# A scaled transpose in place of scale-then-transpose: softmax normalisation on one Trainium2 core

## The chip, the cores and the metric

The kernel runs on one core of one Trainium2 chip. The metric is the device time of one execution in microseconds. PE is TensorE, DVE is VectorE, ACT is ScalarE, POOL is GpSimd and SP is SyncE. Everything is float32.

## The reference, cut to what matters

The program runs two transformer blocks of two layers each on 256 tokens of width 1024. Every attention in it has the same ending: exponentials `p`, a row sum, a division, and a product with the values.

```python
def masked_softmax(s, mask):
    ...
    p = jnp.exp(s - m)
    return p / jnp.maximum(jnp.sum(p, axis=-1, keepdims=True), 1e-30)
...
o_slc = jnp.einsum('bgrqk,bgqkd->bqgrd', masked_softmax(s, smask), vg)
...
p = jax.nn.softmax(s, axis=-1).astype(v.dtype)
return jnp.einsum('bhqk,bkhv->bqhv', p, v)
```

Three mixers use it: NSA (two softmaxes per head, over "selected" and over "window" keys, each with a gate), DSA (16 heads) and MLA (4 heads of width 192). MLA runs three times: on the context stream of layer 0 (256 keys), and on the main stream of layers 0 and 1 (512 keys).

## The kernel before, in words

Each engine has one program of its own, and semaphores join them. The five attentions share one pipeline, written once for each engine as a function `attention`. Its work is cut into **units**. A unit is one block of 128 queries (`qt` is 0 or 1) and two or four heads, in two halves `g`. NSA and DSA have 8 units each. With `qt` = 0 a unit sees 128 keys (a **narrow** unit), with `qt` = 1 it sees 256 (a **wide** unit), and `nsa_units` and `dsa_units` list the four narrow ones first. In both, each half holds two softmaxes (`segs` = 2) side by side. The three MLA stages have 4 units each, with one softmax per half (`segs` = 1); their key count does not depend on `qt`.

A unit goes through these steps:

1. PE, `S`: scores into two PSUM banks (line 647, the helper `mm`).
2. DVE, `largest` (line 2002): mask, scale and row maximum.
3. ACT (line 1566): exponentials from PSUM into the SBUF tile `pr`, with their sums.
4. DVE, `invert` (lines 1989 to 1994): clamp, reciprocal and, in NSA, the gate.
5. POOL (line 1830): for each half and each softmax, `pr` is multiplied in place by its column of `inverses`. The instruction is as wide as the softmax's keys: 128, 256 or 512 elements per partition.
6. PE, `turn` (line 658): `nc.tensor.transpose` of every 128x128 block of `pr` against `ident`, into bank 2 or 3. Before each half it waits for `probs_ready`, which POOL raises. A narrow unit has 4 blocks, a wide one 8; an MLA unit has 4 on the context stream and 8 on the main stream. That makes 48 + 48 + 16 + 32 + 32 = 176 turns.
7. ACT (line 1556) and DVE (line 2017) copy the banks to `pt`, one half each.
8. PE, `V`: the product with the values. ACT copies its result to `yT` (lines 1641, 1673 and 1749).

PE's own order is written out in the loop: `S(i)`, the turns of unit i-2, `V(i-3)`. In NSA, `V` begins with four small products for the compressed keys, whose stationary operand has 15 rows. After each attention PE goes straight on to the output projection.

All waits are in program order on each engine. DMA loads of weights are issued by SP when a ring slot is released by the matmuls that read it, and no load waits for a step of the attention itself. In the trace's tile names, `scr` is the scratch area that holds `pr`, `pt` and the other activations, `tab` holds `ident`, and `small` holds `inverses`.

Of the kernel before, what the change touches and what calls it, by code (L numbers as in the profile page):

```python
# [22 lines left out]
ALU = mybir.AluOpType  # L23
X = mybir.AxisListType.X

P = 128
D = 1024
DC = D // P
T = 256
NT = T // P  # L30
# [132 lines left out]
def program(nc, A):  # L163
    ctx = ExitStack()
    with ctx:
# [23 lines left out]
        SCR = 22528  # L189
        scr = sb("scr", SCR)  # L190
        banks = [ctx.enter_context(nc.psum_tensor(f"bank{i}", [P, 512], F32)) for i in range(8)]
# [7 lines left out]
        ident = tab[:, C_IDENT - C_CAUSAL:C_IDENT - C_CAUSAL + P]  # L199
# [49 lines left out]
        for k, key in enumerate(pieces):  # L249
# [3 lines left out]
            i = min(usable, key=lambda i: (freed[i], i))  # L253
# [45 lines left out]
        inverse_ready, probs_ready, turned = sem("inverse_ready"), sem("probs_ready"), sem("turned")  # L299
# [39 lines left out]
        a0 = Arena(2304)  # L339
# [21 lines left out]
        pr = a0.take(2, 2, 512)  # L361
        pt = a0.take(2, 2, 512)

        a1 = Arena(2304)
# [10 lines left out]
        pr1 = a1.take(2, 2, 512)  # L375
        pt1 = a1.take(2, 2, 512)
# [13 lines left out]
        a2 = Arena(2304)  # L390
# [14 lines left out]
        pr2 = a2.take(2, 2, 512)  # L405
        pt2 = a2.take(2, 2, 512)
# [5 lines left out]
        qTn = a2.take(MH, T)  # L412
        qTr = a2.take(2, T)
        wsT = a2.take(512)
        sgu_gain = brow[:, 0:256]
        sgu_bias = brow[:, 256:512].rearrange("p (c q) -> p c q", c=2)

# [203 lines left out]


        def nsa_units():
            return [(qt, c) for qt in range(NT) for c in range(4)]

        def dsa_units():
            return [(qt, cp) for qt in range(NT) for cp in range(4)]

        def mla_units():
            return [(qt, c) for qt in range(NT) for c in range(MH // 2)]  # L630
# [4 lines left out]
        inverses = small[:, 248:256].rearrange("p (u g s) -> p u g s", u=2, g=2)  # L635
# [3 lines left out]
        def _(pe):  # L639
# [16 lines left out]
            def turn(out, in_, signal=None):  # L656
                k = in_.shape[0]
                ins = nc.tensor.transpose(out, in_, ident[0:k, 0:k])  # L658
                if signal is not None:
                    ins.then_inc(signal, 1)  # L660
                return ins
# [247 lines left out]
                n["gu"] += FC  # L909
                settle()  # L910

            def attention(N, S, V, n_blocks, pt_, pr_):

                u0 = n["unit"]
                pe.wait_ge(dve_read, n["dve"])
                pe.wait_ge(act_read, n["act"])
                if n["turned"] > n["columns_read"]:
                    pe.wait_ge(ada_read, n["turned"])
                    n["columns_read"] = n["turned"]
                for i in range(N + 3):  # L920
                    if i < N:
                        u = u0 + i
                        if u >= 2:
                            pe.wait_ge(exp_done, 2 * (u - 1))
                        S(i, banks[4 + u % 2 * 2:6 + u % 2 * 2])
                    if 2 <= i < N + 2:
                        u = u0 + i - 2
                        nb = n_blocks(i - 2)
                        for g in range(2):
                            pe.wait_ge(probs_ready, 2 * u + g + 1)  # L930
                            if u:
                                pe.wait_ge(turned_copied[g], u)
                            for b in range(nb):
                                turn(banks[2 + g][:, b * P:(b + 1) * P], pr_[:, u % 2, g, b * P:(b + 1) * P],
                                     turned if b == nb - 1 else None)
                    if i >= 3:
                        u = u0 + i - 3
                        for copied in turned_copied:
                            pe.wait_ge(copied, u + 1)
                        if u >= 2:  # L940
                            pe.wait_ge(mixed_copied, u - 1)
                        V(i - 3, banks[u % 2], pt_[:, u % 2])
                n["unit"] += N
                for copied in turned_copied:
                    pe.wait_ge(copied, n["unit"])
# [11 lines left out]
            b = bank_for_dve()  # L957
# [11 lines left out]
            b = bank_for_dve()  # L969
# [7 lines left out]
            for m in range(LC):  # L977
                b = bank_for_dve()
# [3 lines left out]
            for m in range(LC):  # L982
                b = bank_for_act()
# [3 lines left out]
            for m in range(4):  # L987
                b = bank_for_act()
# [3 lines left out]
            for m in range(2):  # L992
                b = bank_for_dve()
# [3 lines left out]
            b = bank_for_act()  # L997
            to_T(b[:, 0:T], w, 256, P, signal=pe_to_act)
            b = bank_for_act()
# [4 lines left out]
            b = bank_for_act()  # L1004
            to_T(b[:, 0:T], w, 0, P, signal=pe_to_act)
            b = bank_for_act()
            for t in range(NT):
                to_tok(b[:, t * P:(t + 1) * P], w, 128, P, t, signal=pe_to_act if t else None)
            b = bank_for_act()
# [5 lines left out]
            for m in range(LC):  # L1015
                b = bank_for_act()
                from_dve()
                for i in range(2):
                    for h in range(2):
# [3 lines left out]
                           signal=pe_to_act if i and h else None)  # L1023

            b = bank_for_act()
# [10 lines left out]
            b = bank_for_dve()  # L1036
            for g in range(2):
                mm(b[g * HD:(g + 1) * HD, 0:NBLK], w2[:, 0, :], h1[:, 0, g, :])
            for j in range(4):
                for g in range(2):  # L1040
                    mm(b[32 * j:32 * j + NBLK, 64 + g * HD:64 + (g + 1) * HD],
                       h1[:, 1, g, :], w2[:, 1, :],
                       signal=pe_to_dve if j == 3 and g else None)
# [4 lines left out]
            for t in range(NT):  # L1048
                for g in range(2):
                    b = bank_for_dve()  # L1050
                    mm(b[:, 0:P], ident, cmp_mask[:, t, 0:P], start=True, stop=False)
                    for c in range(4):
                        mm(b[:, c * 32:c * 32 + NBLK], q0[g * HD:(g + 1) * HD, c, t * P:(t + 1) * P],
                           kc[g * HD:(g + 1) * HD, 0:NBLK], start=False, stop=True,
                           signal=pe_to_dve if c == 3 else None)
            for t in range(NT):
                b = bank_for_dve()
# [6 lines left out]
            units = nsa_units()  # L1064
# [22 lines left out]
                               signal=mixed_done if last and g else None)  # L1087

            ada_pieces(ADA_AT["lru"])
            attention(len(units), S, V, lambda i: 2 * (units[i][0] + 1), pt, pr)  # L1090
            mixed()
            out_proj([("out", 0, 0), ("out", 0, 1)], yT, hT)
            settle()
# [5 lines left out]
            b = bank_for_act()  # L1099
            to_T(b[:, 0:T], w, 0, P, signal=pe_to_act)  # L1100
            b = bank_for_dve()
            for t in range(NT):
                to_tok(b[:, t * P:(t + 1) * P], w, 128, P, t, signal=pe_to_dve if t else None)
            for m in range(4):
                b = bank_for_act() if m % 2 else bank_for_dve()
# [5 lines left out]
            b = bank_for_dve()  # L1111
            to_T_halves(b[:, 0:T], (w3, w3), (256, 256), pe_to_dve)
            b = bank_for_dve()
# [7 lines left out]
            for m in range(8):  # L1121
                for j in (2 * m, 2 * m + 1) if m < 4 else ():
                    t, g, mp = j // 4, j // 2 % 2, j % 2
# [29 lines left out]
                               ptu[:, g, (s * nb + k) * P:(s * nb + k + 1) * P], start=(k == 0), stop=last,  # L1153
                               signal=mixed_done if last and s and g else None)

            attention(len(units1), S1, V1, lambda i: 2 * (units1[i][0] + 1), pt1, pr1)
            mixed()
            out_proj([("out", 1, 0), ("out", 1, 1)], yT, hT)
            settle()
# [3 lines left out]
            def mixers(layer, stream):  # L1163
# [151 lines left out]
                from_dve()  # L1315
                release()
                release()
                attention(len(units2), S2, V2, lambda i: nk // P, pt2, pr2)
                mixed()
                out_proj([("out2", layer, 0), ("out2", layer, 1)], yT)  # L1320
                settle()
# [496 lines left out]
        @block.gpsimd  # L1818
        def _(pool):
            n = {"unit": 0}  # L1820

            def attention(N, segs, pr_, nb_of):
                for i in range(N):
                    u = n["unit"] + i
                    nk = nb_of(i) * P // segs
                    for g in range(2):
                        pool.wait_ge(inverse_ready, 2 * u + g + 1)
                        for s in range(segs):
                            p_ = pr_[:, u % 2, g, s * nk:(s + 1) * nk]
                            ins = nc.gpsimd.tensor_scalar(p_, p_, inverses[:, u % 2, g, s:s + 1], None, ALU.mult)  # L1830
                        ins.then_inc(probs_ready, 1)
                n["unit"] += N

            units, units1, units2 = nsa_units(), dsa_units(), mla_units()
            attention(len(units), 2, pr, lambda i: 2 * (units[i][0] + 1))
            attention(len(units1), 2, pr1, lambda i: 2 * (units1[i][0] + 1))
            for keys_ in (T, 2 * T, 2 * T):
                attention(len(units2), 1, pr2, lambda i: keys_ // P)


        @block.vector
# [660 lines left out]
```

## Time and profile before

| | |
|---|---|
| median of 3 runs | 1844.52 us (1841.97 to 1847.85) |
| the profiled execution, its own time | 1843.93 us |
| its span, first to last instruction | 1842.1 us |
| PE busy | 1614.7 us (88%) |
| DVE, ACT, POOL busy | 714.0, 325.1, 79.9 us |
| mean granted TensorE clock | 0.931 of full |

The profiled execution's time is 1.8 us above its span. A share of busy time is a mean over stages with different limits, so each of the five attentions is read in a window of its own. They lie at 170 to 204 us (NSA), 563 to 594 (DSA), 956 to 970 (MLA, context), 1074 to 1097 and 1538 to 1561 (MLA, main stream, layers 0 and 1). "Clock" is the granted TensorE clock: 1.00 is the 2.4 GHz level and 0.50 the 1.2 GHz level.

### The profile page before, as it was taken

The page shows a single profiled execution, that of the slowest core. Times are in us where ns is not written, and L with a number is a line of the kernel's source. Part 1 is how long each engine was busy: PE and PEld are TensorE (multiplying, and loading weights), DVE is VectorE, ACT ScalarE, POOL GpSimd, SP SyncE. Part 2 cuts the span into 40 slices and gives each one's busy share as a digit, 9 for nine tenths or more (in the row PEclk, how much of TensorE's full clock was granted, in tenths as well). Part 3 has the DMA queues.
Part 4 walks back from the last instruction along what each step waited for, and adds up shares of the span by engine and source line. Part 5 has one row for each costly group of instructions (what it writes and reads, how often), then busy time and mean ns, then how long its engine had stood idle before and what let it go on. Part 6 is the DMA issues. An engine that isn't in the chain of part 4 may idle for free.

```text
span 1842.1 us, 22406 instructions
## 1 busy us (share of the span) xinstructions
PE 1614.7 (88%) x9499; PEld 1166.8 (63%) x9499; DVE 714.0 (39%) x1633; ACT 325.1 (18%) x774; POOL 79.9 (4%) x92
## 2 busy tenths in 40 slices
PE   6998999999998999999788987799998698876565
PEld 4774778888765788888667766645444485732122
DVE  2223367777235388775342243201204414310002
ACT  3032310000215100001231222211001323200000
POOL 0001300000005000000010020000000002000000
PEclk8986999999999999999899997699999799888888
DMA  9637469886842666784442325099997332579997
GB/s 362 209 132 247 162 244 357 320 320 224 263 136 93 228 227 215 289 315 149 136 147 83 137 92 228 28 410 408 409 409 282 115 138 92 228 289 409 409 409 284
DMA packets 168535, 443.69 MB, mean 241 GB/s; under 512 B 7754, under 2 KB 21236, under 8 KB 168436
## 3 DMA queue, kind: packets, MB, share of 16 engines
q1 hardware_dynamic: 168068, 442.13, 64.5%
q8 instruction: 75, 1.23, 0.3%
q14 instruction: 24, 0.20, 0.0%
q10 hardware_dynamic: 368, 0.13, 0.0%
HBM read 441.20 MB, written 1.05 MB: 240 GB/s over the span
## 4 chain that ended last, share of the span: by engine, by line
PE 67%; DMA 9%; DVE 7%; issue 3%; ACT 2%; POOL 2%; PEld 1%; PEldq 0%; ACTq 0%; SPq 0%; DVEq 0%
PE bank L647 65%; DMA ring<-in_w_gate 3%; DMA ring<-in_w_up 3%; POOL scr L1830 2%; PE bank L658 2%; DMA scr<-in_w_gate 1%; DMA scr<-in_w_up 1%; DMA ring<-in_w_down 1%; DVE scr L1878 1%; PEld bank L647 1%; DVE scr L1886 1%; DVE xT L2403 1%; DVE scr L2278 0%; DVE ctxT L2403 0%; DVE scr L2363 0%
## 5 line engine op out<-in xcount | busy, mean ns | idle before, releaser
L647 PE MATMUL bank<-hT,ring 128*128 128x256 f32 (+1 forms) x2576 | 514.5, 390 | 22.6 <-ACT hT L1511 21.0
L647 PEld LDWEIGHTS bank<-hT,ring 128*128 128x128 f32 (+1 forms) x2576 | 418.7, 182 | 115.8 <-issue 37.7
L647 PE MATMUL bank<-scr,ring 128*128 128x256 f32 (+3 forms) x1604 | 351.9, 380 | 14.4 <-DVEq L2246 5.8
L647 PEld LDWEIGHTS bank<-scr,ring 128*128 128x128 f32 (+2 forms) x1604 | 291.0, 190 | 65.0 <-issue 17.6
L1944 DVE SCALAR_TENSOR_TENSOR scr<-scr,csil 128x512 f32<-128x512 f32 x420 | 291.0, 749 | 3.2
L647 PE MATMUL bank<-scr 128*32 128x512 f32 (+8 forms) x1760 | 254.0, 469 | 39.3 <-DMA scr<-in_w_up 9.8
L647 PE MATMUL bank<-ring,scr 128*32 128x512 f32 (+2 forms) x1664 | 209.1, 618 | 50.2 <-DMA ring<-in_w_up 19.7
L647 PEld LDWEIGHTS bank<-scr 128*32 128x32 f32 (+4 forms) x1760 | 150.7, 160 | 140.3 <-issue 83.4
L647 PEld LDWEIGHTS bank<-ring,scr 128*32 128x32 f32 (+2 forms) x1664 | 69.3, 117 | 181.2 <-issue 112.9
L1830 POOL TENSOR_SCALAR scr<-scr,small 128x256 f32<-128x256 f32 (+2 forms) x88 | 79.7, 925 | 1476.3 <-DVE small L1994 1300.1
L2411 DVE TENSOR_TENSOR brow<-brow,bank 128x512 f32<-128x512 f32 x12 | 7.9, 686 | 255.4 <-ACT brow L1798 255.4
L658 PE MATMUL bank<-tab,scr 128*128 128x128 f32 (+2 forms) x301 | 56.9, 323 | 41.1 <-DVE scr L2368 13.0
L1539 ACT ACTIVATE scr<-bank 128x256 f32<-128x256 f32 x44 | 16.9, 385 | 389.4 <-PE bank L647 389.4
L658 PEld LDWEIGHTS bank<-tab,scr 128*128 128x128 f32 (+2 forms) x301 | 40.4, 167 | 58.4 <-issue 17.8
L1900 DVE SCALAR_TENSOR_TENSOR xT<-bank,mods,xT 128x256 f32<-128x256 f32 x48 | 22.8, 483 | 119.3 <-PE bank L647 119.3
L1972 DVE TENSOR_TENSOR scr<-scr,bank 128x256 f32<-128x256 f32 x44 | 18.5, 420 | 129.3 <-ACT scr L1539 129.3
L2421 DVE COPY scr<-bank 128x512 f32<-128x512 f32 x24 | 15.1, 685 | 137.8 <-PEq L1444 137.8
L1798 ACT ACTIVATE brow<-bank 128x512 f32<-128x512 f32 x12 | 6.7, 596 | 316.1 <-PEq L1417 316.1
L647 PE MATMUL bank<-ring,hT 128*128 128x256 f32 (+3 forms) x352 | 60.8, 329 | 0.0
L647 PEld LDWEIGHTS bank<-ring,hT 128*128 128x128 f32 x352 | 54.9, 191 | 5.5 <-issue 0.4
L647 PE MATMUL bank<-hT,ones 128*128 128x256 f32 x144 | 41.4, 422 | 14.6 <-ACT hT L1501 14.6
L1566 ACT ACTIVATE scr<-bank,small 128x256 f32<-128x256 f32 (+2 forms) x88 | 41.0, 474 | 41.8 <-DVE small L2002 37.1
(229 smaller groups left out, 993.2 us busy)
## 6 DMA issues: line engine op xcount, KB each, us to landing
ring<-in_w_gate SPq DMA_DIRECT2D x24, 2048.0 KB, 22.9
ring<-in_w_down SPq DMA_DIRECT2D x24, 2048.0 KB, 23.5
scr<-in_w_ada SPq DMA_DIRECT2D x23, 2048.0 KB, 8.8
ring<-in_w_up SPq DMA_DIRECT2D x18, 2048.0 KB, 23.6
scr<-in_l_mod_w SPq DMA_DIRECT2D x14, 2048.0 KB, 16.0
scr<-in_w_up SPq DMA_DIRECT2D x14, 2048.0 KB, 20.8
ring<-in_l_mod_w SPq DMA_DIRECT2D x10, 2048.0 KB, 9.8
ring<-in_l_ffn_wg SPq DMA_DIRECT2D x10, 2048.0 KB, 13.7
```

The lines of the kernel that those rows point to most:

```text
L647: ins = nc.tensor.matmul(out, lhsT, rhs, start=start, stop=stop, skip_group_check=True)
L658: ins = nc.tensor.transpose(out, in_, ident[0:k, 0:k])
L1539: nc.scalar.activation(sil[:, k % 2, :], banks[k % 2][:, 0:T], ACT.Silu)\
L1566: ins = nc.scalar.activation(pr_[:, u % 2, g, s * nk:(s + 1) * nk], banks[4 + u % 2 * 2 + g][:, s * nk:(s + 1) * nk], ACT.Exp, bias=negs[: ...
L1830: ins = nc.gpsimd.tensor_scalar(p_, p_, inverses[:, u % 2, g, s:s + 1], None, ALU.mult)
L1878: link(nc.vector.reciprocal(std_, std_))
L1886: ins = stt(xn_[:, c, :], src[:, c, :], A_(c), std_, ALU.mult, ALU.mult)
L1900: ins = stt(dst[:, c, :], banks[4 + c // 2][:, (c % 2) * T:(c % 2 + 1) * T], gate(c), dst[:, c, :], ALU.mult, ALU.add)
L1944: ins = stt(acc, w, silu_c, acc, ALU.mult, ALU.add)
L1972: tt(actT[:, f % 4, :], sil[:, k % 2, :], banks[k % 2][:, T:2 * T], ALU.mult)\
L2403: ins = stt(dst[:, c, :], b[:, i * T:(i + 1) * T], mod(2 + layer, 5, c, 1, 1 - s), dst[:, c, :], ALU.mult, ALU.add)
L2421: ins = nc.vector.tensor_copy(ys[s][:, half * 512:(half + 1) * 512], banks[4 + 2 * s + half][:, :])
```

## The change

POOL no longer touches `pr`. It multiplies `ident` by the column of inverses into a new tile `diag`, so that a diagonal matrix holds them; this instruction is always 128 elements wide. PE's step 6 becomes an ordinary matmul with the block of `pr` as stationary operand and `diag` as moving operand. Its result is the block transposed and each query's column multiplied by that query's inverse. And NSA and DSA now take their wide units first. `diag` is 1024 columns at the end of `scr`; it has two buffers, as `pr` has.

```diff
+        assert max(a0.at, a1.at, a2.at) <= SCR - 1024, (a0.at, a1.at, a2.at)
+        diag = scr[:, SCR - 1024:SCR].rearrange("p (u g s q) -> p u g s q", u=2, g=2, s=2)
...
         def nsa_units():
-            return [(qt, c) for qt in range(NT) for c in range(4)]
+            return [(qt, c) for qt in (1, 0) for c in range(4)]
 
         def dsa_units():
-            return [(qt, cp) for qt in range(NT) for cp in range(4)]
+            return [(qt, cp) for qt in (1, 0) for cp in range(4)]
...
                             for b in range(nb):
-                                turn(banks[2 + g][:, b * P:(b + 1) * P], pr_[:, u % 2, g, b * P:(b + 1) * P],
-                                     turned if b == nb - 1 else None)
+                                mm(banks[2 + g][:, b * P:(b + 1) * P], pr_[:, u % 2, g, b * P:(b + 1) * P],
+                                   diag[:, u % 2, g, b * segs // nb, :], signal=turned if b == nb - 1 else None)
...
                         for s in range(segs):
-                            p_ = pr_[:, u % 2, g, s * nk:(s + 1) * nk]
-                            ins = nc.gpsimd.tensor_scalar(p_, p_, inverses[:, u % 2, g, s:s + 1], None, ALU.mult)
+                            ins = nc.gpsimd.tensor_scalar(diag[:, u % 2, g, s, :], ident,
+                                                          inverses[:, u % 2, g, s:s + 1], None, ALU.mult)
                         ins.then_inc(probs_ready, 1)
```

The calls of PE's `attention` pass `segs` as well (2, 2 and 1), and POOL's no longer need `pr` or the block count.

PE at the start of the NSA attention, before (rows with `scr 128x128` are scores, those with `tab,scr` turns, those with `64x128` are `V`):

```order
L647 MATMUL bank<-scr 128x128 x12
L658 MATMUL bank<-tab,scr 128x128 x4
L647 MATMUL bank<-scr 128x128 x4
L658 MATMUL bank<-tab,scr 128x128 x4
L647 MATMUL bank<-scr 64x128 x6
L647 MATMUL bank<-scr 128x256 x4
```

and in the changed kernel, where scores of wide units are `128x256` and the turns are the rows `scr 128x128` of line 650:

```order
L650 MATMUL bank<-scr 128x256 x12
L650 MATMUL bank<-scr 128x128 x8
L650 MATMUL bank<-scr 128x256 x4
L650 MATMUL bank<-scr 128x128 x8
L650 MATMUL bank<-scr 64x128 x10
```

The number of turns and their places in the loop are the same. Their line is now that of `mm`, and the first two halves to be turned have four blocks each in place of two.

POOL, the whole kernel:

```order
-L1830 TENSOR_SCALAR scr<-scr,small 128x128 x16
-L1830 TENSOR_SCALAR scr<-scr,small 128x256 x16
-L1830 TENSOR_SCALAR scr<-scr,small 128x128 x16
-L1830 TENSOR_SCALAR scr<-scr,small 128x256 x24
-L1830 TENSOR_SCALAR scr<-scr,small 128x512 x16
...
+L1831 TENSOR_SCALAR scr<-tab,small 128x128 x88
```

The same 88 instructions, now all of one width.

## Rows read from the trace of the kernel before

**Rows 1.** Busy time by stretch of the attentions, with clock and DMA.
```profile
core 0: us, PE busy (x) PEld busy (x) DVE busy (x) ACT busy (x) POOL busy (x), PEclk, DMA share, GB/s
170.20:176.60 6.40, 4.45 (x28) 3.29 (x28) 4.44 (x31) 3.39 (x17) 2.91 (x6) 0.50 1.03 322
176.60:180.00 3.40, 3.40 (x21) 2.15 (x22) 3.23 (x22) 2.75 (x14) 3.40 (x7) 0.50 1.05 387
180.00:183.40 3.40, 3.40 (x19) 2.25 (x16) 1.08 (x7) 0.93 (x5) 1.85 (x4) 0.50 1.05 392
188.20:203.70 15.50, 12.65 (x134) 8.83 (x132) 9.26 (x39) 7.81 (x29) 11.99 (x14) 1.00 0.35 128
565.70:572.50 6.80, 5.81 (x32) 3.74 (x32) 5.63 (x39) 5.31 (x27) 6.37 (x11) 0.50 1.00 391
1073.60:1096.60 23.00, 22.86 (x128) 14.53 (x128) 10.45 (x36) 9.29 (x24) 12.41 (x8) 1.00 0.47 183
```
**Rows 2.** What PE waited for in the NSA stage (170.2 to 203.9 us).
```profile
PE bank L658 <- POOL scr L1830: 3.3, 5, 1.0
PE bank L647 <- ACT scr L1566: 1.5, 1, 1.5
```
**Rows 3.** The same in the DSA stage (563.3 to 593.7 us).
```profile
PE bank L658 <- POOL scr L1830: 4.4, 5, 1.1
PE bank L647 <- ACT scr L1566: 1.9, 1, 1.9
```
**Rows 4.** The same in the MLA context stage (956.3 to 970.1 us).
```profile
PE bank L658 <- POOL scr L1830: 0.5, 2, 0.3
```
**Rows 5.** POOL's groups by shape, whole kernel: busy us, mean ns.
```profile
L1830 POOL TENSOR_SCALAR scr<-scr,small 128x256 f32<-128x256 f32 x40 | 36.2, 924 | 369.9 <-DVE small L1994 369.3 <-DVE small L1992 0.3
L1830 POOL TENSOR_SCALAR scr<-scr,small 128x512 f32<-128x512 f32 x16 | 24.8, 1565 | 564.3 <-DVE small L1994 564.3
L1830 POOL TENSOR_SCALAR scr<-scr,small 128x128 f32<-128x128 f32 x32 | 18.7, 605 | 542.2 <-DVE small L1994 366.5 <-DVE small L1992 175.6
```
**Rows 6.** PE in order of time, first MLA main stage: start, us.
```profile
1089.08 1.04 PE L658 MATMUL bank<-tab,scr 128*128 128x128 f32 x8
1089.95 1.95 PE L647 MATMUL bank<-scr 128*128 128x128 f32 x16
1091.73 1.22 PE L658 MATMUL bank<-tab,scr 128*128 128x128 f32 x8
```
**Rows 7.** PE in order of time, NSA stage.
```profile
177.87 1.23 PE L658 MATMUL bank<-tab,scr 128*128 128x128 f32 x4
...
193.61 1.46 PE L647 MATMUL bank<-scr 15*64 15x128 f32 x20
195.00 0.66 PE L658 MATMUL bank<-tab,scr 128*128 128x128 f32 x4
196.63 0.66 PE L658 MATMUL bank<-tab,scr 128*128 128x128 f32 x4 [0.98 <-POOL scr L1830]
```
**Rows 8.** PE in order of time, DSA stage.
```profile
563.30 1.16 PE L647 MATMUL bank<-scr 64*128 64x128 f32 x16 [0.72 <-issue]
...
580.50 1.72 PE L647 MATMUL bank<-scr 128*64 128x128 f32 x16
582.16 0.66 PE L658 MATMUL bank<-tab,scr 128*128 128x128 f32 x4
...
591.32 2.00 PE L647 MATMUL bank<-scr 128*64 128x128 f32 x32
```
**Rows 9.** The chain of waits, 1074 to 1100 us, shares by line.
```profile
by line: PE bank L647 83.6%; PE bank L658 15.3%; ACT scr L1749 1.5%; issue 1.0%
```
**Rows 10.** The chain of waits at the start of the last experts: start, us.
```profile
1622.17 10.87 PE bank L647 x97
1633.04 25.31 DMA scr<-in_w_gate
```
**Rows 11.** Busy time by stretch before the last experts, columns as Rows 1.
```profile
1605.00:1615.00 10.00, 4.13 (x20) 3.44 (x18) 7.75 (x25) 4.06 (x7) 0.00 (x0) 0.50 0.00 1
```

More of the change, by code:

```diff
@@ L910, in ffn, with attention @@
                 settle()
-            def attention(N, S, V, n_blocks, pt_, pr_):
+            def attention(N, S, V, n_blocks, pt_, pr_, segs):
                 u0 = n["unit"]
@@ L1089, in _ @@
             ada_pieces(ADA_AT["lru"])
-            attention(len(units), S, V, lambda i: 2 * (units[i][0] + 1), pt, pr)
+            attention(len(units), S, V, lambda i: 2 * (units[i][0] + 1), pt, pr, 2)
             mixed()
@@ L1154, in V1 @@
                                signal=mixed_done if last and s and g else None)
-            attention(len(units1), S1, V1, lambda i: 2 * (units1[i][0] + 1), pt1, pr1)
+            attention(len(units1), S1, V1, lambda i: 2 * (units1[i][0] + 1), pt1, pr1, 2)
             mixed()
@@ L1317, in mixers @@
                 release()
-                attention(len(units2), S2, V2, lambda i: nk // P, pt2, pr2)
+                attention(len(units2), S2, V2, lambda i: nk // P, pt2, pr2, 1)
                 mixed()
@@ L1820, in _, with attention @@
             n = {"unit": 0}
-            def attention(N, segs, pr_, nb_of):
+            def attention(N, segs):
                 for i in range(N):
                     u = n["unit"] + i
-                    nk = nb_of(i) * P // segs
                     for g in range(2):
@@ L1828, in attention @@
                         for s in range(segs):
-                            p_ = pr_[:, u % 2, g, s * nk:(s + 1) * nk]
-                            ins = nc.gpsimd.tensor_scalar(p_, p_, inverses[:, u % 2, g, s:s + 1], None, ALU.mult)
+                            ins = nc.gpsimd.tensor_scalar(diag[:, u % 2, g, s, :], ident,
+                                                          inverses[:, u % 2, g, s:s + 1], None, ALU.mult)
                         ins.then_inc(probs_ready, 1)
                 n["unit"] += N
[L1834 to L1838, printed above, removed]
+            attention(len(nsa_units()), 2)
+            attention(len(dsa_units()), 2)
+            for _ in range(3):
+                attention(len(mla_units()), 1)
         @block.vector
```

## The prediction

> **What bounds the kernel now.** I read the page first (PE busy 88%), then the table of stretches over the five attentions, since only they change; then what PE waited for in each, then PE in order of time, to price one turn.
>
> In the two MLA main stages PE is the bound. It is busy 22.86 of 23.00 us [rows 1], and the chain of waits there is PE's matmuls and turns, with no step of POOL in it [rows 9]. POOL works 12.41 us of these 23 and nobody on the chain waits for it. In the NSA and DSA stages POOL is the bound while the wide units run: PE stands 3.3 and 4.4 us waiting for it [rows 2, 3], up to 1.1 us at a time (0.98 between the halves of a wide NSA unit [rows 7]), and works 12.65 of the last 15.50 us of NSA while POOL works 11.99 [rows 1]. One half of a wide unit costs POOL two instructions of 0.92 us [rows 5]. In the MLA context stage PE is the bound but for 0.5 us [rows 4]. A second thing matters in NSA and DSA: they start at half clock. It is 0.50 from 170.2 to 183.4 us and again from 565.7 to 572.5 [rows 1], so 11.3 and 5.8 us of PE work run there at half speed.
>
> What lies behind the attentions passes a shift on. The output projection follows at once on PE. Before the last experts no weights move at all (DMA share 0.00 from 1605 to 1615 us [rows 11]); loading begins again when PE's expert matmuls release slots, and the chain goes from them to the DMA [rows 10]. So DMA does not hide a late attention, and a microsecond in an attention is a microsecond at the end.
>
> **The price of a turn.** Eight turns take PE from 1089.08 to 1089.95 us, when the next group starts: 0.87 us, 0.109 each. Eight ordinary products of the same shape (128x128 stationary, 128 columns moving) are recorded as 16 matmuls and last from 1089.95 to 1091.73: 1.78 us, 0.223 each [rows 6]. An ordinary float32 product is two records where a transpose is one. The new step 6 is just such a product, and a diagonal moving operand should cost what a full one costs. So each turn gets 0.114 us dearer at full clock. At half clock four turns took 1.23 us with their tail [rows 7] against 0.66 at full, so there I double it. All 176 turns: **+20.1 us** of PE work.
>
> **The Trainium skill**, page "TensorE: Matmul & The Clock Gate", section Terms, calls the transpose mode 4x faster for float32. By that rule a turn would go from 0.109 to 0.436 us; the trace shows 0.223 for the product and I take the trace. It is a rival below.
>
> **POOL.** All 88 instructions become 128 wide, 0.605 us [rows 5]: 40 save 0.32 and 16 save 0.96 us, in all 28 us of POOL time. What this can give back is what PE waited for POOL: 3.3 + 4.4 + 0.5 = **8.2 us** [rows 2 to 4]. In the main MLA stages it gives nothing.
>
> **Stage by stage.** PE's fixed work comes from starts. Wide `V` is 2.00/2 = 1.0 us, two narrow `S` are 1.16, and narrow `V` plus wide `S` is 582.16 - 580.50 = 1.66 [rows 8]. I take narrow `V` at 0.6, so wide `S` is 1.06. The compressed products are 195.00 - 193.61 - 1.0 = 0.39 [rows 7].
>
> - *NSA.* Fixed: 4(1.06 + 0.58) + 4(1.0 + 0.6) + 8 x 0.39 = 16.1. Turns before: 48 x 0.109 plus about 0.1 at each of 16 switches of group, 6.8. Waits 4.8 [rows 2]. Half clock adds 11.3/2 = 5.6. Sum 33.3, measured 33.5: the account closes. After: 16.1 + 6.8 + 5.5 = 28.4 of work. The waits for POOL in the wide units go, since PE now needs about 4.4 us per wide unit and POOL 2.4. What is late instead is the filling of the pipeline: the first units are wide, so maximum, exponentials and inverse of unit 0 take longer before the first turn can start (1.5 us of waiting for ACT before; I take 2.6 in all). The half clock is the open point. With wide units first, PE has some 4 us of scores without a gap from 170.2, where before it stood idle after 2. I take it that the clock rises after 3 to 7 us instead of 13, and costs 2.0. Sum 33.0: **-0.5 us**.
> - *DSA.* Fixed 13.0, turns 6.8, waits 6.3 [rows 3], half clock 2.9: 29.0, measured 30.0 (1.0 unaccounted). After: 13.0 + 6.8 + 5.5, waits 2.5, half clock 0.7 (it may not fall at all), 1.0: 29.5, **-0.5 us**.
> - *MLA context.* 16 x 0.114 = 1.8, less 0.5, plus about 0.2 where the first product after a wait cannot preload its weights: **+1.5 us**.
> - *MLA main, twice.* 32 x 0.114 = 3.65 plus 0.15 for the same: **+3.8 us** each, nothing to set against it.
>
> The order alone, wide first, costs no instruction. It lets the last unit of NSA and DSA, whose steps nothing covers, be narrow; that is inside the sums above. `ident` as POOL's operand in place of `pr`, and the new tile, cost nothing that I can see: width and element type are those of the 605 ns row.
>
> Sum: -0.5 - 0.5 + 1.5 + 7.6 = +8.1 us against the profiled execution's own 1843.93 (span 1842.1 and 1.8 around it): **1852.0 us**. The median of the runs is 0.6 above that execution, well inside their spread of 6 us, so I leave it there.
>
> **Rivals.**
>
> 1. *The clock stays low under the wide units.* If it rises only at 183.4 and 572.5 us as before, the dearest units fall into the slow stretch. NSA: 28.4 + 5.6 + 2.5 = 36.5, +3.0. DSA: 25.3 + 3.4 + 3.0 = 31.7, +1.7. Total 13.8 us: 1857.7. For it: PE was busy 3.40 of 3.40 us from 176.6 and the clock stayed at 0.50 [rows 1]. Against: those 3.4 us held narrow scores, turns and products of 15 rows; after the next 3.4, which held wide scores, it rose.
> 2. *Full clock and nothing late.* No new filling wait, and no half clock in either stage: 20.1 - 8.2 - 5.6 - 2.9 = +3.4: 1847.3, inside what can be told from no change. For it: PE has more to do. Against: the first scores start cold either way.
> 3. *The second record is hidden*, and the change is faster. If a product against a diagonal kept PE for one record's time, as a transpose does, only the 8.2 us of waits for POOL would be left: 1835.7. It decides below 8.2/176 = 0.047 us extra per turn. Against it: no float32 product in these stages goes at less than two records.
> 4. *Four times.* 176 x 0.327 - 8.2 = +49 us: 1893. The Trainium skill's sentence above gives it; the 1.95 us of rows 6 speak against it.
>
> On the clock the Trainium skill, same page, Part 4, says that a transpose does not count as PE work in the way a product does. The row at 176.6 us agrees. By that rule products in place of turns raise the clock sooner, which speaks for rival 2 against rival 1.
>
> **How the numbers follow.** A measurement of this kernel tells a difference of about 0.3%, 5.5 us, from none. Forecast 0.58 (of it 0.05 within 5.5 us), rival 1 0.16, rival 2 0.20 (0.05 of it slower by more), rival 3 0.04, rival 4 0.02. That is slower 0.53 + 0.16 + 0.05 + 0.02 = 0.76, no change 0.20, faster 0.04. The range goes from rival 2, taken a little above its centre, to rival 1 with the runs' own spread: 1845 to 1860. It leaves out rivals 3 and 4 and the edges.
>
> **What would show it.** In the profile after: 88 POOL instructions of 605 ns; the step-6 products at about 112 ns a record, 16 in 1.8 us per main MLA unit; main MLA stages of 26.8 us; no wait of PE for POOL in wide units; clock 1.00 from 177 us at the latest; DMA and experts unchanged but later. I am wrong if the main MLA stages grow by less than 3 us each, if NSA or DSA change by over 3 us either way, or if what follows takes the shift back.

## The result, and the profile after

The changed kernel takes **1848.38 us** (median of 22 runs, 1845.53 to 1853.89), the kernel before 1842.76 us in the 22 runs it was compared with. The ratio is 1.0032 with a 95% interval of 1.0022 to 1.0042: slower by 5.9 us, between 4.1 and 7.7. Single profiled executions spread as much as this: in twelve of them NSA began between 167.3 and 174.7 us, though the code before it is the same. The clock was at 0.50 for 27.3 us from about 122 us on in those that began first, and for 44.4 us in the one that began last. So the account below is made in the five stages, from PE's first score to the end of its last `V` in each. They repeat to 0.1 us in profiles in which the clock falls and rises at the same places, and do not where it doesn't, as NSA will show.

Times of the stages in us; "half" is how long the granted clock was at 0.50 near their start.

| | NSA | half | DSA | half | MLA ctx | MLA main | MLA main | sum |
|---|---|---|---|---|---|---|---|---|
| before | 33.48 | 13.6 | 30.02 | 6.8 | 13.32 | 22.86 | 22.86 | 122.54 |
| changed | 32.36 | 3.4 | 30.46 | 3.4 | 14.28 | 26.42 | 26.42 | 129.94 |
| difference | -1.12 | | +0.44 | | +0.96 | +3.56 | +3.56 | +7.40 |

The stages are 7.4 us longer, inside the interval of the timed runs. The profiled span grew by 3.3 us only (1842.1 to 1845.4), because NSA began at 167.5 us in place of 170.2, before any changed instruction had run, and because 1.4 us less passed between and behind the stages.

The NSA figure is one draw. Two runs below have the changed kernel's NSA program unaltered, and their profiles show 32.92 us (clock at 0.50 for 6.9 us) and 33.74 us (0.50 for 3.4 us, 1.00 for 3.4, 0.50 again for 3.4). A second profile of the kernel before shows 34.35. So NSA changed by something between -2.0 and +0.3 us, and its tenths are not to be read. DSA took 30.46 to 30.48 us in the same three profiles and 30.02 and 30.10 before, and the main MLA stages repeat to 0.01 us.

The stretches of the attentions in the changed kernel, columns as in [rows 1] (busy us and count for PE, PEld, DVE, ACT, POOL, then clock, DMA share, GB/s):

```profile
167.50:170.90 3.40, 3.40 (x16) 2.71 (x16) 1.20 (x7) 0.29 (x1) 0.00 (x0) 0.51 1.00 227
170.90:199.90 29.00, 27.17 (x274) 21.60 (x272) 20.58 (x116) 18.56 (x79) 18.89 (x32) 1.00 0.74 277
558.60:563.40 4.80, 2.59 (x22) 2.15 (x24) 3.09 (x17) 3.64 (x11) 1.06 (x2) 1.00 0.64 193
563.40:566.80 3.40, 3.40 (x18) 2.75 (x14) 2.80 (x16) 2.07 (x9) 3.32 (x7) 0.50 1.01 409
566.80:589.10 22.30, 21.63 (x222) 18.03 (x221) 13.25 (x72) 15.30 (x63) 14.40 (x25) 1.00 0.23 86
954.00:968.30 14.30, 14.21 (x96) 11.13 (x96) 7.50 (x36) 6.70 (x23) 4.80 (x8) 1.00 0.80 282
1069.80:1096.20 26.40, 26.38 (x160) 18.27 (x160) 10.93 (x36) 9.36 (x23) 4.82 (x8) 1.00 0.41 160
1083.40:1096.00 12.60, 12.60 (x114) 12.53 (x112) 4.41 (x13) 4.32 (x10) 1.81 (x3) 1.00 0.01 3
```

PE is now busy 27.17 of 29.00 us in NSA and 21.63 of 22.30 in DSA, where it had stood idle a fifth of the late NSA stretch [rows 1]. In the main MLA stage it is busy all the time, as before, but with 160 records in place of 128: the 32 turns have become 64 records. The last row is a stretch of nothing but 128-column products, turns and `V` alike. From 1083.47 to 1095.96 us 112 records start, 0.112 us apart. That is 0.224 us for a turn, as priced from [rows 6].

What PE waited for in NSA (167.5 to 199.9 us), with total, times and longest:

```profile
PE bank L650 <- ACT scr L1569: 1.5, 1, 1.5
PE bank L650 <- DVE mods L1918: 0.3, 1, 0.3
PE bank L650 <- POOL scr L1831: 0.3, 1, 0.3
```

and in DSA (558.6 to 589.1):

```profile
PE bank L650 <- ACT scr L1569: 2.2, 1, 2.2
PE bank L650 <- issue: 0.7, 1, 0.7
PE bank L650 <- POOL scr L1831: 0.6, 2, 0.4
```

The waits for POOL fell from 3.3 and 4.4 us [rows 2, 3] to 0.3 and 0.6, and those that are left (at 197.3 us, and at 586.0 and 587.1) stand before narrow units. POOL's work itself, 79.7 us in three groups before [rows 5], is one group:

```profile
L1831 POOL TENSOR_SCALAR scr<-tab,small 128x128 f32<-128x128 f32 x88 | 52.1, 602 | 1503.1 <-DVE small L1995 1324.7 <-DVE small L1993 177.7
```

The chain of waits from 1070 to 1100 us, through the first main MLA stage, was 83.6% products and 15.3% transposes [rows 9]:

```profile
by line: PE bank L650 99.0%; ACT scr L1752 1.3%; issue 0.9%
...
1069.82 26.44 PE bank L650 x160
```

and at the start of the last experts:

```profile
1624.26 10.80 PE bank L650 x97
1635.07 25.36 DMA scr<-in_w_gate
```

The DMA begins to hold the experts after the same 97 matmuls as in [rows 10], at 1635.07 in place of 1633.04 us. That is 2.0 us later, where the second main MLA stage had ended 3.0 us later (1563.77 in place of 1560.77). From the end of that stage to the end of the span it is 281.7 us in place of 281.4, so by the end nothing was taken back.

### The profile page after: what moved, and what is told of

Same layout as the page of the kernel before. It is cut to its first block, busy times and chain, and to the rows that moved or that the text cites. A ratio compares the mean times of both kernels' runs of the same rounds, so it can differ in the third digit from the quotient of the medians.

```text
span 1845.4 us, 22758 instructions
## 1 busy us (share of the span) xinstructions
PE 1629.5 (88%) x9675; PEld 1188.2 (64%) x9675; DVE 713.7 (39%) x1633; ACT 325.1 (18%) x774; POOL 52.3 (3%) x92
## 4 chain that ended last, share of the span: by engine, by line
PE 69%; DMA 9%; DVE 6%; issue 3%; ACT 2%; PEld 1%; PEldq 0%; POOL 0%; DVEq 0%; ACTq 0%; SPq 0%
PE bank L650 68%; DMA ring<-in_w_gate 3%; DMA ring<-in_w_up 3%; DMA scr<-in_w_gate 1%; DMA scr<-in_w_up 1%; DMA ring<-in_w_down 1%; PE bank L661 1%; DVE scr L1879 1%; PEld bank L650 1%; DVE scr L1887 1%; DVE xT L2404 1%; DVE scr L2279 0%; ACT scr L1569 0%; PEldq L1447 0%; DVE scr L2364 0%
## 5 line engine op out<-in xcount | busy, mean ns | idle before, releaser
L650 PE MATMUL bank<-hT,ring 128*128 128x256 f32 (+1 forms) x2576 | 508.1, 387 | 22.6 <-ACT hT L1514 21.0
L650 PE MATMUL bank<-scr,ring 128*128 128x256 f32 (+3 forms) x1604 | 352.7, 382 | 13.3 <-DVEq L2247 5.8
L650 PE MATMUL bank<-scr 128*32 128x512 f32 (+8 forms) x2112 | 299.2, 440 | 39.3 <-DMA scr<-in_w_up 9.9
L650 PEld LDWEIGHTS bank<-scr 128*128 128x128 f32 (+3 forms) x2112 | 194.4, 165 | 150.3 <-issue 83.9
L1831 POOL TENSOR_SCALAR scr<-tab,small 128x128 f32<-128x128 f32 x88 | 52.1, 602 | 1503.1 <-DVE small L1995 1324.7
L1542 ACT ACTIVATE scr<-bank 128x256 f32<-128x256 f32 x44 | 16.9, 384 | 388.1 <-PE bank L650 388.1
L661 PE MATMUL bank<-tab,scr 128*128 128x128 f32 (+3 forms) x125 | 25.8, 351 | 33.3 <-DVE scr L2369 13.8
L650 PE MATMUL bank<-scr,ones 128*32 128x512 f32 (+2 forms) x244 | 39.6, 509 | 7.4 <-ACT scr L1504 5.1
## 6 DMA issues: line engine op xcount, KB each, us to landing
ring<-in_w_gate SPq DMA_DIRECT2D x24, 2048.0 KB, 22.9
```

What stands on the lines that cost most here:

```text
L650: ins = nc.tensor.matmul(out, lhsT, rhs, start=start, stop=stop, skip_group_check=True)
L1542: nc.scalar.activation(sil[:, k % 2, :], banks[k % 2][:, 0:T], ACT.Silu)\
L1831: ins = nc.gpsimd.tensor_scalar(diag[:, u % 2, g, s, :], ident, inverses[:, u % 2, g, s:s + 1], None, ALU.mult)
```

## The experiments

Two theories stood against each other. *Price*: a turn as a product costs PE 0.114 us more wherever it stands, and NSA and DSA earn it back from POOL's waits and the clock. *Order*: in NSA and DSA the new order of units decides, through the filling of the pipeline and the place of the slow clock. Each kernel was timed against the kernel before on the same chip, except two single executions that are named as such. The stage times of a kernel come from one profiled execution.

### Only the order

```diff
-            return [(qt, c) for qt in range(NT) for c in range(4)]
+            return [(qt, c) for qt in (1, 0) for c in range(4)]
```

and the same for `dsa_units`, in the kernel before.

> Only the order of the units changes (wide first in NSA and DSA); POOL still scales the exponentials and PE still transposes. My theory (the order shortens what is uncovered at the end of a stage and lets the clock rise sooner, whatever POOL and PE do): NSA 1 to 2.5 us shorter, DSA about 1 us shorter, MLA stages unchanged, in all 2 to 3.5 us faster than before. Rival (wide units first only make the filling of the pipeline longer): no gain or up to 2 us slower.

Ratio 1.0000 (0.9987 to 1.0013). Stages: NSA 32.8, DSA 29.2, MLA unchanged, in all 1.5 us shorter. DSA's 0.8 us is about what my theory asked for, NSA's 0.7 and the sum are less; the timed runs show no gain at all, and allow for 1.5 us. The reason for the small gain in NSA is the clock. This is its order of stretches:

```profile
166.90:170.30 3.40, 3.05 (x15) 2.75 (x16) 1.01 (x6) 0.00 (x0) 0.00 (x0) 0.50 1.00 210
170.30:173.70 3.40, 1.56 (x12) 0.71 (x9) 2.94 (x16) 2.84 (x12) 1.62 (x2) 1.00 1.04 380
173.70:180.50 6.80, 5.86 (x24) 4.18 (x24) 6.11 (x32) 4.08 (x16) 6.80 (x9) 0.50 1.05 388
```

The wide scores did bring the clock up at 170.3, as I had argued. Then PE was busy 1.56 of 3.40 us while it waited for the first exponentials, and the clock fell again, now under the turns of wide units. No turn had run by then, so transposes are not the cause of this fall. It also happens with products: in the run with the product issued twice (below), whose NSA program is that of the changed kernel, the clock did the same.

```profile
167.10:170.60 3.50, 3.15 (x16) 2.77 (x17) 0.99 (x6) 0.00 (x0) 0.00 (x0) 0.51 1.01 208
170.60:174.00 3.40, 1.75 (x14) 0.98 (x12) 2.93 (x18) 2.82 (x12) 1.59 (x3) 1.00 1.04 378
174.00:177.40 3.40, 3.40 (x18) 3.17 (x17) 2.66 (x17) 1.79 (x8) 3.15 (x6) 0.50 1.05 386
```

So wide units first raise the clock early but do not by themselves keep it, whatever the turns are.

### The change without its order

The changed kernel with narrow units first (the same two lines the other way).

> The change with its order undone: diagonal and products, narrow units first. Theory: MLA stages as in the changed kernel (+1.0, +3.5, +3.5 us), NSA and DSA each 0.5 to 3 us longer than in the changed kernel, so 9 to 12 us slower than before. Rival (the order matters nothing): the same as the changed kernel, 5.6 us slower.

Ratio 1.0036 (1.0023 to 1.0050), 6.6 us slower than before. Stages: NSA 32.6, DSA 29.9, MLA as in the changed kernel; the sum is 129.6 us, against 129.9. My expectation of 9 to 12 us was wrong and its rival right: in the changed kernel the order is worth nothing that these runs can tell. DSA loses 0.6 by it; NSA's 32.4, 32.9 and 33.7 us lie on both sides of this 32.6.

### Only PE's half

```diff
-                                turn(banks[2 + g][:, b * P:(b + 1) * P], pr_[:, u % 2, g, b * P:(b + 1) * P],
-                                     turned if b == nb - 1 else None)
+                                mm(banks[2 + g][:, b * P:(b + 1) * P], pr_[:, u % 2, g, b * P:(b + 1) * P],
+                                   ident, signal=turned if b == nb - 1 else None)
```

> Only PE's half of the change: an ordinary product with the identity in place of the transpose; POOL scales the exponentials as before, narrow units first. Theory (a turn costs 0.114 us more on PE, whatever the moving operand holds): main MLA stages 3.5 us longer each, context stage about 1 us, NSA and DSA 1 to 2 us longer each, 10 to 12 us slower in all. Rival (the cost is the wait for the diagonal, not the product): MLA stages unchanged, under 2 us slower.

Ratio 1.0047 (1.0031 to 1.0064), 8.7 us slower. The main MLA stages take 26.4 us each, to 0.01 us those of the changed kernel, with POOL still scaling the exponentials over 512 columns:

```profile
by line: PE bank L647 97.0%; issue 2.8%; ACT scr L1749 1.3%
...
1071.52 26.44 PE bank L647 x160
```

So the 3.56 us a stage are the price of the product alone. It makes no difference there whether the moving operand is the identity or the diagonal, nor how long POOL works. NSA, though, did not get 1 to 2 us longer. It got 0.9 shorter (32.6), with its order and POOL's work untouched, while DSA got 1.1 longer (31.1). The next but one tells why.

This run also tells what the narrower POOL instruction is worth once the turns are products. It differs from the run before it (the change without its order) in POOL's half alone. NSA takes 32.6 us in both, with no wait for POOL here at all, DSA 31.1 against 29.9, the context stage 14.4 against 14.3, the main stages the same. With PE slower, POOL's old work of 3.7 us a wide unit hides behind it but for this wait in DSA:

```profile
PE bank L647 <- POOL scr L1830: 1.3, 4, 0.4
```

So of the 3.3 and 4.4 us that PE waited for POOL, 3.3 and 3.1 went because PE's own work grew, and POOL's half of the change earns about 1.3 us in all.

### Only POOL's half

The changed kernel with `nc.tensor.transpose` against `ident` again. Its results are wrong, since nothing divides by the sums; it serves only to price the two halves.

> Only POOL's half of the change: POOL writes the diagonal, PE transposes against the identity as before, wide units first. It leaves out the division by the sums, so nothing is normalised. Theory (POOL's width held up the wide units of NSA and DSA): PE no longer waits for POOL there, NSA about 4 and DSA about 4 us shorter, MLA main unchanged, 7 to 9 us faster than before. Rival (PE would wait for ACT or DVE instead): NSA and DSA no shorter than with the order alone, 2 to 3.5 us faster.

Ratio 0.9942 (0.9928 to 0.9956), 10.7 us faster. Stages: NSA 29.6, DSA 25.8, MLA context 12.7, main 22.7 each, 9.0 us less than before in sum. Of this 1.5 us had come with the order alone; the other 7.6 are NSA 3.2, DSA 3.4, context 0.6 and main 0.2 each, and POOL's width is all that the edit changed. Less than half of it is waiting. In NSA PE's waits fell by 0.5 us (for POOL from 2.5 to 1.7), and the rest is the clock: with the order alone PE was busy 11.4 us at 0.50, here 5.8, and by the forecast's own estimate busy time at 0.50 costs half of itself.

```profile
170.20:173.40 3.20, 3.17 (x16) 2.74 (x16) 0.97 (x5) 0.06 (x1) 0.00 (x0) 0.51 1.03 277
197.30:199.90 2.60, 2.58 (x20) 1.51 (x18) 0.09 (x2) 0.27 (x1) 0.00 (x0) 0.50 0.00 0
```

In DSA 1.7 us are waits and 1.3 the clock. One profile each can't say whether POOL's speed kept the clock up or chance did.

The whole change pays 16.4 us of stage time (129.9 - 113.5) for step 6 as a product: NSA 2.7, DSA 4.6, context 1.6 and main 3.74 each.

### The clock, looked at again

> The kernel before once more, for a second profile. Theory (with transposes the clock stays at half through the first turns of NSA and DSA): half clock for about 10 to 14 us at the start of NSA and 7 us in DSA, as in the first profile; NSA 33 to 34 us, DSA 30 us. Rival (the place of the half clock is chance): stretches of other length, as short as with products (7 and 3.4 us).

> The run with products by the identity once more, for a second profile. Theory (ordinary products bring the clock back sooner than transposes, at the same order of units): half clock for 7 us or less at the start of NSA and 3.4 us in DSA, against 14 to 17 and 7 us in the two profiles of the kernel before. Rival (chance): stretches as long as in the kernel before.

Both are single executions. The kernel before, and then the run with products by the identity; they have the same order and the same POOL work:

```profile
169.10:186.20 17.10, 14.96 (x81) 9.25 (x80) 11.90 (x76) 10.04 (x47) 11.17 (x18) 0.50 1.04 355
186.20:202.60 16.40, 14.26 (x152) 10.04 (x152) 9.98 (x46) 9.16 (x33) 12.65 (x14) 1.00 0.41 154
565.00:571.90 6.90, 6.08 (x34) 3.98 (x36) 5.97 (x39) 5.41 (x29) 6.63 (x12) 0.51 1.00 386
```

```profile
169.10:175.90 6.80, 5.00 (x29) 3.86 (x25) 5.70 (x39) 4.68 (x24) 4.66 (x8) 0.50 1.03 346
175.90:186.20 10.30, 10.30 (x93) 7.78 (x94) 8.88 (x53) 7.53 (x32) 8.95 (x13) 1.00 1.04 397
```

With transposes NSA runs 17.1 us at half clock here and 13.6 in the first profile; with products 6.8 in both of its profiles. DSA has 6.8 and 6.9 with transposes, 3.4 twice with products. The change without its order has narrow units first and products too, and shows 6.8 and 3.4 once more:

```profile
169.50:176.30 6.80, 5.01 (x29) 3.82 (x25) 5.70 (x39) 4.64 (x24) 4.65 (x8) 0.50 1.03 338
```

The fall comes 0.8 us behind the start of NSA in the second profile of the kernel before and 1.0 us behind it in those with products, so they start alike. Two profiles on one side and three on the other make chance unlikely. That is what makes NSA shorter although PE has more to do in it. It is also told by busy time: with transposes PE was busy 14.96 of 17.10 us, and the clock stayed low; with products it was busy 5.00 of the first 6.80, and the clock rose.

The Trainium skill's page "TensorE: Matmul & The Clock Gate", Part 4, says that transposes do not count as PE work in the way products do. These runs agree, with 13.6 and 17.1 us against 6.8 three times. But products are not the only way. The run with POOL's half alone turned by transposes and had 3.4 us of half clock in the first part of each stage (and again from 197.3 us, at the end of NSA), with wide units first and short waits. And with products and wide units first three profiles of one NSA program had 3.4, 6.9 and 3.4 + 3.4 us. So a product in place of a transpose is one of several things that the stretch hangs on.

### MLA undone

PE and POOL use the old step 5 and 6 where `segs` is 1:

```diff
+                                if segs == 1:
+                                    turn(banks[2 + g][:, b * P:(b + 1) * P], pr_[:, u % 2, g, b * P:(b + 1) * P],
+                                         turned if b == nb - 1 else None)
+                                    continue
```

> The change in NSA and DSA alone; the three MLA stages scale on POOL and transpose as before. Theory (each stage pays for itself and nothing between them takes a shift back): the MLA stages are those of before (13.3, 22.9, 22.9 us), NSA and DSA those of the changed kernel (32.4 and 30.5), together 0.7 us less than before: within 0.3% of before, and 5 to 8 us faster than the changed kernel. Rival (part of the loss lies outside the MLA stages): over 3 us slower than before.

Ratio 1.0015 (1.0003 to 1.0026), 2.8 us slower than before. Stages: NSA 32.9 (half clock for 6.9 us this time), DSA 30.5, MLA 13.3, 22.9 and 22.9, their sum 0.1 us less than before. The three MLA stages are those of before, as expected, and by the two ratios 3.1 of the 5.9 us went with them (by the medians 4.2 of 5.6), where 5 to 8 were expected. The timed runs still put this kernel 0.6 to 4.8 us above before, where its stages say none. So the rival, over 3 us slower, is not excluded. I have no cause for that remainder. One profile does not settle it, since this NSA program took from 32.4 to 33.7 us.

### The product issued twice in MLA

```diff
+                                for _ in range(2 if segs == 1 and nb == 4 else 1):
+                                    last = b == nb - 1 and (segs == 2 or nb == 2 or _ == 1)
...
```

around the product, in the two main MLA stages of the changed kernel.

> The changed kernel with every step-6 product of the two main MLA stages issued twice (the second overwrites the first with the same values). Theory (PE is the bound there and its time comes 1:1 at the end): each of these stages 32 x 0.224 = 7.2 us longer than in the changed kernel, the whole 14.3 us slower than it, about 20 us slower than before. Rival (the loading of expert weights or the experts take part of a late attention back): under 10 us slower than the changed kernel.

1862.87 us, ratio to before 1.0116 (1.0092 to 1.0141): 21.4 us slower than before, 14.5 above the changed kernel's median. Each main stage takes 33.57 us, 7.15 more. So PE time in these stages comes out at the end nearly one to one, within what four executions can tell (16.9 to 26.0 us slower than before). The profiles say where: between the two main stages 439.3 us passed here and 441.1 in the changed kernel, and from the end of the second to the end of the span 280.8 and 281.7. In all twelve profiles that last stretch takes 280.8 to 281.7 us, wherever it starts between 1554 and 1579 us, so nothing behind the last attention takes a delay back.

### A version that beats both: VectorE takes a share

From the kernel before, with wide units first. VectorE scales the second softmax of each half in NSA and DSA, POOL the first, and PE waits for both:

```diff
+                            if u < 16:
+                                pe.wait_ge(dve_scaled, 2 * u + g + 1)
...
-                        for s in range(segs):
+                        for s in range(1):
...
+                    if segs == 2:
+                        nk = nb_of(i) * P // segs
+                        p_ = (pr if u < 8 else pr1)[:, u % 2, g, nk:2 * nk]
+                        dve.wait_ge(inverse_ready, 2 * u + g + 1)
+                        ts_(p_, p_, inverses[:, u % 2, g, 1:2], None, ALU.mult).then_inc(dve_scaled, 1)
```

> A candidate to beat both: transposes as before, wide units first, and in NSA and DSA the second softmax of each half is scaled by VectorE right after its inverse, so POOL scales one of two. MLA as before. Theory (POOL's time per wide unit, 3.6 us, was the bound; with 1.8 us it is PE at about 3.5): NSA about 30 us, DSA about 26.5, 5 to 8 us faster than before, close to the run in which POOL wrote only the diagonal. Rival (VectorE becomes late with the maxima, or the two engines hinder each other at the same tile): NSA and DSA no better than with the order alone, within 2 us of before.

Ratio 0.9977 (0.9964 to 0.9989), 4.2 us faster than before. NSA 31.5, DSA 27.4. It falls just short of the expectation. PE waits for POOL 1.0 us in NSA and 0.2 in DSA, but POOL's instructions got longer beside VectorE's. In NSA and DSA they take 1.08 us at 256 columns and 695 ns at 128, against 924 and 605 [rows 5]. The mean of 1029 in the first row below holds eight of the MLA context stage too, which VectorE does not share and which kept their 0.92 us; the third row is one of NSA's in order of time:

```profile
L1833 POOL TENSOR_SCALAR scr<-scr,small 128x256 f32<-128x256 f32 x24 | 24.6, 1029 | 919.3 <-DVE small L1997 742.4 <-DVE small L1995 176.7
L1833 POOL TENSOR_SCALAR scr<-scr,small 128x128 f32<-128x128 f32 x16 | 11.1, 695 | 9.7 <-DVE small L1995 5.5 <-DVE small L1997 4.1
172.65 1.08 POOL L1833 TENSOR_SCALAR scr<-scr,small 128x256 f32<-128x256 f32 x1 [172.22 <-DVE small L1995]
```

And VectorE's copies of the turned blocks are late: PE waits 2.7 us for them in NSA.

The next kernel gives VectorE only the second softmax of half 1, a quarter of the work:

```diff
-                            if u < 16:
-                                pe.wait_ge(dve_scaled, 2 * u + g + 1)
+                            if u < 16 and g:
+                                pe.wait_ge(dve_scaled, u + 1)
...
-                        for s in range(1):
+                        for s in range(segs - 1 if g and segs == 2 else segs):
...
-                    if segs == 2:
+                    if segs == 2 and g:
```

> As the candidate before, but VectorE scales only one softmax of four in NSA and DSA (the second of half 1), so it works 0.35 us a wide unit in place of 0.7 and POOL 2.8 us in place of 1.8. Theory (in the candidate before PE waited for VectorE's late copies, so less work for it is better as long as POOL stays under PE's 3.5 us): NSA 31 us or less, DSA under 28, 5 to 7 us faster than before. Rival (POOL is late again, at 2.8 us plus what VectorE costs it at the shared tile): no better than the candidate before, 2 to 4 us faster than before.

Ratio **0.9965** (0.9955 to 0.9976), 6.4 us faster than before and, by the two ratios, 12 us faster than the change. The interval overlaps that of the half share (0.9964 to 0.9989), so a quarter is not shown to be better than a half. NSA takes 30.4 and DSA 26.0 us, close to the run with POOL's half alone (29.6 and 25.8). NSA began in a stretch at full clock here, which fell only 5.5 us later, so its 30.4 is a favourable draw. What PE still waits for in NSA:

```profile
PE bank L648 <- ACT scr L1569: 2.1, 1, 2.1
PE bank L659 <- DVE scr L2025: 1.7, 3, 0.6
PE bank L659 <- POOL scr L1833: 1.1, 3, 0.5
PE bank L648 <- DVE mods L1920: 0.3, 1, 0.3
```

POOL's wait is down from 3.3 to 1.1 us, with transposes kept at half the price of products. POOL's instructions keep their length here (934 and 602 ns in the mean), and VectorE's share of the scaling is what takes longer: 456 and 346 ns, against 353 and 287 with the half share.

## Why the prediction was right, and where it was off

The forecast was +8.1 us and slower. The timed runs give +5.9 (4.1 to 7.7), the stages +7.4, and the time lies in the range. What carried it is the price of a turn in the MLA stages. The small sums for NSA and DSA came out near by luck: two steps in them, why the clock rises and why PE stops waiting for POOL, were wrong or half wrong, and NSA spreads by more than the change that was forecast for it. Of the 3.6 us between 1852.0 and 1848.38, 1.2 is that the sum was added to an execution above the later median (1843.93 against 1842.76).

- *The price of a turn.* Read from [rows 6] as 0.223 us for a product against 0.109. It measured 0.224, and the run with PE's half alone shows that it is all of the main stages' loss. Each main stage grew by 3.56 us (forecast 3.8). No run shows the 0.15 us that was added for a product that cannot preload its weights: 32 x 0.114 alone is 3.65.
- *MLA context.* +0.96 against a forecast of +1.5. The run with POOL's half alone splits it. Its context stage took 12.68 us, so 16 products cost 14.28 - 12.68 = 1.60 more than 16 turns (forecast 1.8), and what POOL had cost before was 13.32 - 12.68 = 0.64 (forecast 0.5). The added 0.2 did not appear here either.
- *NSA.* -1.1 in this profile against -0.5; the other profiles allow for -2.0 to +0.3, so the forecast's closeness says little. In this profile the pipeline's filling was mis-sized: 2.6 us of waits were allowed, and 1.5 for ACT and 0.3 for POOL came. The half clock cost half of 3.40 busy us, 1.7, where 2.0 were forecast. With the 28.4 of work that makes 31.9; 0.5 of the 32.36 is unaccounted.
- *DSA.* +0.4 against -0.5, the one wrong sign. The term was the half clock, put at 0.7 us with the hope that it "may not fall at all". The first scores ran at full clock, with PE busy 2.59 of 4.80 us. Then, behind the wait of 2.2 us for the first exponentials, the clock fell at 563.4, and PE was busy all of 3.40 us in it, which costs 1.7. The waits, 2.2 + 0.6, were near the 2.5.
- *Why the clock rises sooner.* The forecast credited the wide scores. With the order undone NSA still had only 6.8 us of half clock. With the order alone, and in one profile of the changed NSA program, the clock fell back after 3.4 us at full. At one order of units, products alone brought 13.6 and 17.1 us down to 6.8; the wide scores may have brought the rest in some executions, and no run isolates that.
- *POOL.* Of the 8.2 us of waits, 3.3 + 4.4 became 0.3 + 0.6, and the 0.5 in the context stage went. The size is as forecast. But the forecast credited all 8.2 to POOL's narrower instruction. With products and POOL as wide as before, 0 + 1.3 were left, so most of it went because PE's own longer work covers POOL: 4.4 us a wide unit, by the forecast's own figure, is more than POOL's old 3.7 as well.
- *The rivals.* Rival 1 (clock low until 183.4 and 572.5 us) was refuted: in three profiles of the changed NSA program the clock is at 1.00 from 177.4 us at the latest, and in DSA from 569.9. Rival 2 (1847.3 us) is nearest to the timed median of 1848.4. By its mechanism it is not what happened, since the clock did fall and PE did wait for the first exponentials; the +7.4 us of the stages are nearer to the forecast. Rivals 3 and 4 fell with the 0.224 us.
- *Passing on.* A late attention comes out at the end; the doubled product showed it at 14.5 us, by the medians, for 14.3. On the way the stretches between the stages move: the one from the context stage to the first main stage took 104.0 us before and 101.5 in the changed kernel, with the clock at 0.50 for 6.8 and 3.4 us in it.

The chance for "slower by over 0.3%" was 0.76, and the measured 0.32% stands right at that edge: its interval, 0.22 to 0.42%, reaches to both sides.

## What to carry to other kernels

Before work is folded from a slow side engine into PE, look at which stages have PE as their bound: there the fold costs its full price, and here three of five stages were such. Price a transpose against a product from two neighbouring rows; here, in float32, they took 0.109 and 0.224 us. Ask which half of a change removes a wait: waits for a side engine also go when PE's own work gets longer, and here POOL's narrower instruction earned only 1.3 us beside the dearer turns. Where a side engine is only a little too slow, hand a part of its work to an engine with time to spare before changing the algebra; here that gave 4 to 6 us where the change lost 6.

## What the runs showed that was not expected

- At one order of units and one load on POOL, the clock stayed at 0.50 for 13.6 and 17.1 us with transposes and for 6.8 us, twice, with products (and once more with products and POOL's narrower instruction). More PE work made the NSA stage 0.9 to 1.8 us shorter.
- Where VectorE scaled one softmax of each half and POOL the other, POOL's instruction took 1.08 us in place of 0.92 at 256 columns, and 695 ns in place of 605 at 128. With the quarter share it was VectorE's that took longer. The Trainium skill's "GPSIMD Engine Reference", Specifications, names SBUF interfaces shared with VectorE; that would fit, and no run here separates it from other causes.
- NSA began 2.7 us earlier in the changed kernel's profile with identical code before it, which is half of the change's whole effect. The stretch at 0.50 before it had lasted 27.3 us in place of 34.1.
- One and the same NSA program took 32.4, 32.9 and 33.7 us in three profiles, by where the clock fell and rose. A single profile can't tell a microsecond in such a stage.
